# Trunk start: modulation columns with the adaLN weights stationary, two weight loads earlier, and a shorter mask chain

**Profiler page.** One profiled execution on the slowest core, in us unless ns is written; L12 is line 12 of the kernel. 1 busy time (PEld: TensorE's weight loads), 2 busy tenths in 40 slices (PEclk: granted clock), 3 DMA queues, 4 the chain that ended last, 5 costly groups with the idle time before them and its releaser, 6 DMA issues. The chain is left out here.

```text
span 3093.9 us, 51670 instructions
## 1 busy us (share of the span) xinstructions
PE 2769.9 (90%) x19346; PEld 2473.1 (80%) x19346; DVE 1821.5 (59%) x3651; ACT 1206.1 (39%) x2126; POOL 802.9 (26%) x1190
## 2 busy tenths in 40 slices
PE   6999999995999797868997499999999999999990
PEld 2888788774777576757886399999999999999990
DVE  6566433224555497964555666666666666666645
ACT  3622133222555443433333144444444444444432
POOL 4244000005556254750001101111111111111103
PEclk8999999997999898978997599999999999999995
DMA  7377632418888322213334546555556666655656
GB/s 296 100 234 232 207 112 99 163 57 192 191 193 189 110 88 72 70 68 137 111 109 147 202 163 189 187 186 186 187 191 192 192 192 192 191 187 187 190 196 259
DMA packets 325403, 513.96 MB, mean 166 GB/s; under 512 B 57658, under 2 KB 215490, under 8 KB 323682
## 3 DMA queue, kind: packets, MB, share of 16 engines
q1 hardware_dynamic: 292882, 410.18, 41.9%
q0 software_dynamic: 20256, 67.65, 8.0%
q10 hardware_dynamic: 12096, 33.94, 2.9%
HBM read 404.96 MB, written 122.52 MB: 170 GB/s over the span
## 5 line engine op out<-in xcount | busy, mean ns | idle before, releaser
L2809 DVE TENSOR_TENSOR ex_wlow<-ex_w,ex_whigh 128x2048 fp32r<-128x2048 f32 x189 | 433.3, 2293 | 116.8 <-ACT ex_whigh L2751 115.8
L2751 ACT ACTIVATE ex_whigh<-ex_w 128x2048 fp32r<-128x2048 f32 x189 | 361.4, 1912 | 106.0 <-PE ex_Y L2636 106.0
L2626 POOL DMA_INDIRECT ff_rows<-ex_YR,ex_sel_out x32 | 82.3, 2572 | 1014.4 <-DVE ex_YC L2801 1009.5
L2634 PE MATMUL ex_G<-ex_xs_high,ex_whigh 128*128 128x272 f32 x1024 | 302.4, 295 | 2.3 <-DVE ex_xs_low L2793 2.3
L2634 PE MATMUL ex_Y<-ex_hs_high,ex_whigh 128*128 128x272 f32 x1024 | 301.2, 294 | 0.0
L2636 PE MATMUL ex_G<-ex_xs_high,ex_wlow 128*128 128x272 f32 x1024 | 297.6, 291 | 0.0
L2634 PE MATMUL ex_U<-ex_xs_high,ex_whigh 128*128 128x272 f32 x1024 | 296.7, 290 | 0.0
L2636 PE MATMUL ex_U<-ex_xs_high,ex_wlow 128*128 128x272 f32 x1024 | 296.4, 289 | 0.0
L2636 PE MATMUL ex_Y<-ex_hs_high,ex_wlow 128*128 128x272 f32 x1024 | 296.4, 289 | 0.0
L2635 PE MATMUL ex_G<-ex_xs_low,ex_whigh 128*128 128x272 f32 x1024 | 295.6, 289 | 0.0
L2635 PE MATMUL ex_U<-ex_xs_low,ex_whigh 128*128 128x272 f32 x1024 | 294.8, 288 | 0.0
(11 more groups left out here) (408 smaller groups left out, 7344.7 us busy)
## 6 DMA issues: line engine op xcount, KB each, us to landing
ex_w<-in_w_gate SPq DMA_DIRECT2D x64, 1024.0 KB, 4.9
ex_w<-in_w_up SPq DMA_DIRECT2D x64, 1024.0 KB, 7.5
ex_w<-in_w_down SPq DMA_DIRECT2D x64, 1024.0 KB, 7.0
hg_rows<-hg_pool_rows SPq DMA_DIRECT2D x68, 256.0 KB, 2.9
hp_w<-in_ada_w SPq DMA_DIRECT2D x64, 256.0 KB, 3.5
at_k_high<-key_parts SPq DMA_DIRECT2D x64, 256.0 KB, 4.1
hg_pool_rows<-hp_res ACTq DMA_DIRECT2D x34, 384.0 KB, 2.5
hp_w<-in_w_in SPq DMA_DIRECT2D x48, 256.0 KB, 3.2
```

The costliest lines, as they stand in the source:

```text
L2626: pool.indirect_dma_start(ff_d, bass.IndirectOffsetOnAxis(ap=sel_out[0:n, i:i + 1], axis=0), src, None, compute_op=ALU.add).then_inc(s_sc, 16)
L2634: nc.tensor.matmul(out, wh, xh, start=start, stop=False)
L2751: nc.scalar.activation(h, v, ACT.Copy).then_inc(s_high, 1)
L2809: nc.vector.tensor_tensor(l, v, h, ALU.subtract).then_inc(s_low, 1)
```

**Starting point.**

- median of three runs: 3110.12 us (3102.08 to 3113.68)
- the profiled execution, its own time: 3095.59 us, span 3093.9 us
- TensorE busy: 2769.9 us (90%)
- VectorE busy: 1821.5 us (59%)
- ScalarE busy: 1206.1 us (39%)
- GpSimd busy: 802.9 us (26%)
- mean granted TensorE clock: 0.941 of full speed
- first product of the input projection starts: 67.28 us

**Task.**

```python
def _modulation(cond, ada_w_l, ada_b_l):
    m = jax.nn.silu(cond) @ ada_w_l + ada_b_l            # (1, 1024) @ (1024, 6 * 1024)
    return jnp.split(m[:, None, :], 6, axis=-1)

def layer(x, cond, l, attend, s0_f, s0_b):
    sh1, sc1, g1, sh2, sc2, g2 = _modulation(cond, ada_w[l], ada_b[l])
    u = rms_norm(x, norm_pre_mix[l]) * (1 + sc1) + sh1
    mix, k, v, s_f, s_b = _token_mixers(u, w_in[l], ...)  # begins with u @ w_in
    ...

# pooling mixer: sum over a centred window / its length - the token itself, windows 2/4/8/16
    pooled.append(win_sum / (hi - lo).astype(jnp.float32)[:, None] - af[:, :, gi])
```

**Change tried.** The products for the modulation columns have the weights stationary (128 x 128 blocks) and the two condition columns moving, and write columns directly; the row copies on VectorE and the turning back on TensorE are gone. The second `ada_w` chunk is issued ahead of `w_in` pieces 3 to 5, and chunks three and four ahead of pieces 6 and 7. The eight small operations at the end of `fill_pool_cur` are two that cover all four variants. The low parts of pieces 6 and 7 come after the first pair of tiles, and the fourth window's chain comes after tiles 2 and 3.

```diff
@@ fill_pool_cur
-    for v in range(4):
-        link(nc.vector.tensor_tensor(cur[:, v, gi, :], band[:, gi, :], cnt[:, v, :], ALU.mult))
-        link(nc.vector.tensor_tensor(cur[:, v, gi, :], cur[:, v, gi, :], g.ident[:, :], ALU.subtract))
+    every = lambda x: x.unsqueeze(1).to_broadcast([P, 4, P])
+    link(nc.vector.tensor_tensor(cur[:, :, gi, :], every(band[:, gi, :]), cnt[:, :, :], ALU.mult))
+    link(nc.vector.tensor_tensor(cur[:, :, gi, :], cur[:, :, gi, :], every(g.ident[:, :]), ALU.subtract))
@@ trunk_in, SyncE
                 load_ada(0)
+                load_ada(1)
                 for y in range(3, 6):
-                    load_piece(y)
-                load_ada(1)
-                for y in range(6, KD):
                     load_piece(y)
                 load_ada(2)
                 load_ada(3)
+                for y in range(6, KD):
+                    load_piece(y)
@@ trunk_in, TensorE
-                def turn(c):
-                    pe.wait_ge(s_rowcp, c + 1)
+                for c in range(4):
+                    pe.wait_ge(s_ada[c], 16)
                     for i in range(4):
                         o = 2 * (4 * c + i)
-                        last = nc.tensor.transpose(mc1[:, o:o + 2], mrow[:, c * C + i * P:c * C + (i + 1) * P], g.ident[0:2, 0:2])
+                        for k in range(KD):
+                            last = nc.tensor.matmul(mc1[:, o:o + 2], wada[:, c, k, i * P:(i + 1) * P], colT[:, k:2 * KD:KD],
+                                                    start=(k == 0), stop=(k == KD - 1), skip_group_check=True)
                     last.then_inc(s_mc, 1)
-
-                for c in range(4):
-                    pe.wait_ge(s_ada[c], 16)
-                    if c >= 2:
-                        pe.wait_ge(s_rowcp, c - 1)
-                    for k in range(KD):
-                        last = nc.tensor.matmul(rps[c % 2][0:2, :], colT[:, k:2 * KD:KD], wada[:, c, k, :], start=(k == 0), stop=(k == KD - 1))
-                    last.then_inc(s_row, 1)
-                    if c >= 1:
-                        turn(c - 1)
-                turn(3)
@@ trunk_in, VectorE
-                def take_row(c):
-                    dve.wait_ge(s_row, c + 1)
-                    nc.vector.tensor_copy(mrow[:, c * C:(c + 1) * C], rps[c % 2][0:2, :]).then_inc(s_rowcp, 1)
-
-                for gi, pieces in enumerate((range(3, 6), range(6, KD), (), ())):
+                for gi, pieces in enumerate((range(3, 6), (), ())):
                     fill_pool_cur(nc, g, pom, band, ti, tf, cnt, gi, link)
                     for x in pieces:
                         low_part(x)
-                    take_row(gi)
-                nc.vector.memset(done[:, :], 0.0).then_inc(s_cur, 1)
...
                     for t in pair:
                         token_low(t)
+                    if 0 in pair:
+                        for x in range(6, KD):
+                            low_part(x)
+                fill_pool_cur(nc, g, pom, band, ti, tf, cnt, 3, link)
+                nc.vector.memset(done[:, :], 0.0).then_inc(s_cur, 1)
                 for t in range(4, 8):
                     rows_normed(t)
```

More of the change, by code:

```diff
@@ L250, in trunk_in @@
             u = early.sb("n_u", [P, UR, KD, P])
-            mrow = u[0:2, 0:2].rearrange("p a k c -> p (a k c)")
         wHb, wLb = m.sb("hp_w_high_b", [P, PLACES - OWN, C], F32R), m.sb("hp_w_low_b", [P, PLACES - OWN, C], F32R)
@@ L255, in trunk_in @@
         mc1, cps, mc2, gps = ps[2], ps[3], tp[2], tp[3]
-        rps = ps[0:2]
         s_small, s_silu, s_ct, s_col, s_mc, s_mod = (m.sem("mod_" + x) for x in ("small", "silu", "ct", "col", "mc", "mod"))
-        s_row, s_rowcp = m.sem("mod_row"), m.sem("mod_rowcp")
         s_ada = [m.sem(f"mod_ada{i}") for i in range(4)]
```

**After the run.** The kernel now needs 0.6% more time.

The changed kernel takes 3126.36 us, the median of six runs (3121.81 to 3129.88), against 3109.13 us for six runs of the kernel before (3102.08 to 3114.52): 17.2 us longer, ratio 1.006, 95% interval 1.0047 to 1.0073. The profiled execution after has a span of 3121.5 us, that of the kernel before 3093.9 us.

The account below looks back on a forecast made before the run. TensorE was taken to bound the projection: 256 records at 0.15 us take 38 us, ending near 57 us; with splits of 1.3 us the first product comes some 3 us later. Forecast 3113 us, range 3096 to 3127 us.

Parts of the forecast that it names:

- What sets the start of the projection: Projection's first product: set by scale and shift vectors, taken at 55.53 us; VectorE's chains end near 42 us, so TensorE decides.
- The clock: Modulation products on TensorE: full clock doubted, since transposes with 128 moving columns left it at 0.50 and two columns stream less.
- The price at half clock: Modulation products: 0.10 to 0.20 us a record; with 0.15, 256 records take 38 us and end near 57 us.
- The way to slower: Modulation products: half clock doubles a record to 0.20 us, 51 us in all, columns near 70 us, kernel 3126 us; chance 0.16.
- The gain at full clock: Modulation products at 0.10 us a record, 6.4 us a chunk: fourth chunk ends near 45 us, gain about 10 us, 3100 us.
- The removed wait and the shorter chain: Before the projection: TensorE's 4.21 us wait for the second weight load and a VectorE mask chain of about 6.5 us go.
- The two weight splits behind the first tile pair: Between the vectors and the first product: the moved splits add 1.3 us.
- The late fourth mask chain: Token tiles 9 to 16: the late chain delays them, but they have slack.

**Why the prediction was wrong.**

The main cause: the modulation products with stationary weights are 256 records, each with a full 128-column weight load and two moving columns, and under that stream TensorE does not run at 2.4 GHz: in the profiled execution it kept the pace of 1.2 GHz from the first record to the last, and in the runs in which the clock was up at its start it fell from 1.00 to 0.50 while TensorE was busy throughout. At 1.2 GHz a record takes 0.213 us, so the four chunks take 54.6 us in one unbroken group; the shift and scale vectors are taken at 72.83 us instead of 55.53 us, and the first product of the projection starts at 85.80 us instead of 67.28 us. The kernel became 17.2 us slower (ratio 1.006, 1.0047 to 1.0073). With that form alone put into the kernel before, it took 3125.51 us against 3105.22 us, nearly the same ratio, 1.0057 (1.0041 to 1.0072); with the row products put back into the changed kernel, it took 3097.07 us and was faster than before, 0.9974 (0.9959 to 0.9989).

- **What sets the start of the projection.** The prediction said that the vectors taken right after TensorE's modulation work set it, and that TensorE, not VectorE, would still decide after the change. Right: VectorE ended its mask chains at 39.41 us (42 us forecast) and then waited 33.43 us for the products. The 18.5 us lost at the first product are close to the 17.2 us lost at the end of the kernel.
- **The clock.** The prediction doubted that the new products would run at the full clock, from transposes that ran beside a granted clock of 0.50. Right, and shown by the run with eight row products ahead of them: the same instruction went at some 20 records in 2 us while the clock read 1.00 and at 11 when it read 0.50, with TensorE busy all the time. The prediction gave the two moving columns as the reason; no run separates them from the other traits of this stream, so that stays an argument. The Trainium skill's page "TensorE: Matmul & The Clock Gate", section "What's actually happening", says that "the default state is throttled, and activity releases the throttle". The traces agree so far as there are two levels and the engine falls back to the lower one; they add that a stretch in which the profile counts TensorE and its weight loads as busy throughout (2.00 of 2 us each, with the row products ahead) can be at 0.50.
- **The price at half clock: the step that failed.** The prediction put a record at half clock between 0.10 and 0.20 us and took the middle, 0.15 us, so 38 us in all and the columns ready near 57 us. No row stood behind the middle. The measured price is 0.213 us, 1.9 times the 0.11 us at full clock. That one term is 256 x (0.213 - 0.15) = 16 us, and it turns a first product forecast some 3 us later into what was measured, 18.5 us later. The way to slower that the prediction named, with a chance of 0.16, was the case that came: it put the record at 0.20 us, the columns near 70 us (72.83 measured) and the kernel at 3126 us. The trace of the kernel before held a guide to the price: its transposes, which also load full weights for short products, took 3.67 us for 16 at the start and 1.91 us later, and from 59 to 61 us, at a granted clock of 0.50, eight of them filled 1.75 us, 0.22 us each. Two rows of its TensorE:

```profile
14.79 3.67 PE L546 MATMUL n_tp<-ident,n_x 128*128 128x128 f32 x16 [3.83 <-DVE n_x L802]
...
74.97 1.91 PE L546 MATMUL n_tp<-ident,n_x 128*128 128x128 f32 x16
```

- **The gain at full clock.** 3100 us, some 10 us less, was forecast for the case that the clock held. No run reached that case. In the one with a row product after every eight new ones the clock fell to 0.50 and stayed there to the end of the stream, and the kernel took 3155.73 us. So it stays open what this form would bring at 2.4 GHz. An estimate from the pace of the first records at that level is 256 x 0.11 = 28 us of TensorE time, and the row products take 4 x 7.0 = 28 us there; the form would save the copies and the turning, not TensorE's time in the products.
- **The removed wait and the shorter chain.** Both are there, and both were right in kind: with the row products back, the first two chunks ran without the wait of 4.21 us and the columns came at 50.49 us. That kernel's first product came 3.8 us earlier than before, while its median is 8.1 us lower (interval 3 to 13 us). The part beyond 3.8 us has no place in the trace that was found, and the interval reaches down to about 3.4 us. The two profiled spans settle nothing here: they differ by only 1.4 us (3092.5 against 3093.9 us), because the profiled execution of the kernel before was some 10 us under its median.
- **The two weight splits behind the first tile pair.** Forecast 1.3 us; they take 1.28 us, and the way from the vectors to the first product went from 11.75 us (55.53 to 67.28) to 12.97 us (72.83 to 85.80).
- **The late fourth mask chain.** The slack forecast for token tiles 9 to 16 held. ScalarE waits 4.57 us for one of them, but TensorE is busy for 99.97 us of the 100 in which that falls, and the kernel with the row products back, which has the late chain too, was faster than before. The row of ScalarE's timeline and the stretch of the kernel after:

```profile
105.71 1.06 ACT L643 ACTIVATE hp_sum_sig<-n_x 128x1024 f32<-128x1024 f32 x1 [4.57 <-DMA n_x<-in_x_sample]
```
```profile
100.00:200.00 100.00, 99.97 (x541) 85.80 (x540) 60.15 (x124) 51.59 (x107) 25.93 (x37) 1.00 0.53 168
```

**What to carry to other kernels.**

Making the large operand stationary to save moving columns trades streaming for weight loads. Here 256 records with two moving columns each took 0.11 us apiece at best, as long as a transpose with 128, and the stream of them ran at 1.2 GHz, where a record took 0.213 us. Price such a change at both clock levels, taking about twice the full-clock row for the lower one, before deciding that it comes out even. And read the clock from the pace of a known instruction when the clock column shows no change since the start of the trace.

**What the runs showed of the hardware that was not expected.**

- A record with a full 128 x 128 float32 weight load and two moving columns (0.11 us at 2.4 GHz, 0.213 us at 1.2 GHz) costs as much as a transpose with 128 moving columns: 16 of those take 1.91 us and 3.65 us, which, less the last one's length, is (1.91 - 0.27) / 15 = 0.109 us and (3.65 - 0.42) / 15 = 0.215 us. The Trainium skill's page "TensorE: Matmul & The Clock Gate", section "LDWEIGHTS (loading the stationary operand)", gives a load as its columns / 1.2 ns, so 107 ns for 128. The spacing of the records at 2.4 GHz, some 113 ns, comes near that; at 1.2 GHz it was 213 ns.
- Two records of 512 moving columns after each sixteen of the short ones did not bring the clock back: it reads 0.50 from 30 us to the end of that stream.
- The clock column can be silent at the start of a trace. In the changed kernel it reads 1.00 for all of the first 100 us, although the pace of the transposes there is half of the later one. In the kernel before it reads 1.00 from 14 to 18 us, where 16 transposes took 3.67 us.
